# Gate and up products of a mixture-of-experts layer, turned round: 32 rows of tokens stationary on four column tiles

## The chip, the cores and the metric

One core of one Trainium2 chip. The metric is the device time of one execution in microseconds (us). The engines are PE (TensorE matmul; PEld is its weight load), DVE (VectorE), ACT (ScalarE), POOL (GpSimd) and SP (SyncE, which here only issues DMAs).

## What is computed

One layer of a bidirectional encoder over 768 tokens (256 of a prompt, 512 of a sample): a mixing part, then a hierarchical mixture of experts, then a gated embedding. The change is in the experts. There are 16 of them, each token goes to two, and the kernel keeps f32 throughout.

```
for e in range(N_EXPERTS):                       # 16; t is (768, 1024)
    hdn = jax.nn.silu(t @ w1[e]) * (t @ w3[e])   # 1024 -> 512, gate and up
    out = out + gate[:, e:e + 1] * (hdn @ w2[e]) # 512 -> 1024, down
```

## The kernel before

The program is written by hand, one stream of instructions for each engine, tied together by semaphores (`wait_ge`, `then_inc`); a wait holds up everything behind it on its engine. After the mixing part and the routing it runs sixteen rounds, one for each expert (and further ones for experts that get more than 160 tokens; in this run there are none). Round r handles the tokens of expert r, up to `CAP` = 160 rows; their number is a value in `table`. Rounds of even and odd number (`par` 0 and 1) use different slots of the weight ring and different buffers; rounds 0 and 1 are written out, the others stand in a loop of two.

*Weights.* SP loads three blocks of 2 MB for a round (`load_expert`): gate and up as (128, 8, 512) with the 1024 inputs on the partitions, and down. The slots of gate and up are loaded anew when `gu_full` says that the round two before is done with them, the slot of down when the down products are (`yhi_full`, `thi_full`).

*Tokens.* POOL gathers the rows of a round with five indirect DMAs. DVE turns them (`turn_rows`, L1809, five 32-row transposes of 128x256) into `xT`, inputs on the partitions, tokens along the row. It does so one round ahead.

*Gate and up* (`hidden`, L1035). For each of four slices f of 128 hidden units, eight products over the 1024 inputs for gate and eight for up: a 128x128 block of the weights is stationary, the tokens (n = 128, or 160 where there are more than 128) move. Hidden units so land on the partitions, tokens along the row. The slices go in two halves: f = 0, 1 into banks 0 and 1, f = 2, 3 into banks 2 and 3; each half raises `gu_full`.

*The hidden values.* For each half ACT takes SiLU of 160 columns of two slices (`silu_half`, L1358), DVE multiplies by up (`hid_half`, L1871 for the first 128 tokens, L1872 for the other 32), ACT rounds a copy to the high part (`hid_high_half`, L1364, L1366), DVE subtracts to get the low part (L1874, L1876).

*Down* (`down`, L1044 to L1046). Products in f32r, three for each slice and output half: high x high, high x low, low x high. Output half j goes to bank 6 + j. The first two slices are multiplied when half 0 of the hidden values is there, the other two after half 1. The split of the down weights into high and low is made in the round itself: ACT copies eight pieces of 128x512 (`down_high`, L1373), DVE subtracts eight (`split_down`, L1883). Rounds of more than 128 rows have a `further_down` (L1053, L1056) for the other 32, into banks 4 and 5.

*Output* (`y_out`). DVE copies bank 6 and the further rows (L1889, L1892, L1894, L1896), ACT copies bank 7 and bank 5 (L1380, L1389) and issues the stores (L1385 for 96 rows where there are at most `FEW` = 96, L1387 for 128, then L1395 or L1397).

The order on each engine in a round: PE gate/up, down, further down; ACT `down_high`, half 0, half 1, `y_out`; DVE `split_down`, half 0, `turn_rows` of the next round, half 1, `y_out`. Ahead of the rounds DVE clears columns 128 to 159 of banks 0 to 3 (L1814).

Elsewhere PE uses tiles of the array at one place: the gates of the recurrent part (`gate_quarter`, L845) are f32 products of 64x64 on the four quarters of the array, with 512 or 256 moving columns.

Of the kernel before, what the change touches and what calls it, by code (L numbers as in the profile page):

```python
# [27 lines left out]
P = 128  # L28
# [12 lines left out]
DE = 512  # L41
# [13 lines left out]
CLASSES = (128, 160)  # L55
# [8 lines left out]
def hybrid_encoder_kernel(nc, x_prompt, x_sample, p_prompt, p_sample, g_mix, w_in, conv_w, conv_b, lru_w_a,  # L64
# [13 lines left out]
    with ExitStack() as ctx:  # L78
# [130 lines left out]
        silu = regR[:, 0:F4 * CAP].rearrange("p (f s) -> p f s", f=F4)  # L209
# [66 lines left out]
        gu_full, silu_done, hid_done = sem("gu_full"), sem("silu_done"), sem("hid_done")  # L276
        hid_raw, hid_high = sem("hid_raw"), sem("hid_high")
        more_raw, more_high, more_done = sem("more_raw"), sem("more_high"), sem("more_done")
# [204 lines left out]
        def _(sp):  # L483
# [85 lines left out]
            with sp.Fori(1, NE // 2) as i:  # L569
                for par in range(2):  # L570

                    done = 2 * i + par - 1
                    gu, down = [(gu_full, 2 * done)], [(yhi_full, done), (thi_full, done)]
                    load_expert(par, 2 * i + par, (gu, gu, down))
            sp.wait_ge(routed, 1)
            more = sp.value_load(table[0:1, T_NUM:T_NUM + 1], min_val=0, max_val=MAX_OVER)
            with sp.If(more > 0):
                with sp.Fori(0, more) as j:
                    e = sp.value_load(table[0:1, bass.ds(j + T_EXP, 1)], min_val=0, max_val=NE - 1)
                    gu, down = [(gu_full, 2 * (NE + j))], [(yhi_full, NE + j), (thi_full, NE + j)]  # L580
# [5 lines left out]
            sp.wait_ge(gu_full, 2 * (NE - 1))  # L586
            for a, s in enumerate((1, 2)):
# [177 lines left out]
        def _(pe):  # L765
# [273 lines left out]
            def down(out, par, j, chunks):  # L1039

                for f in chunks:
# [17 lines left out]
            def by_size(count, body, sizes=CLASSES):  # L1059

                if len(sizes) == 1:
                    body(sizes[0])
                    return
                low = sizes[:len(sizes) // 2]
                with pe.If(count < low[-1] + 1):
                    by_size(count, body, low)
                with pe.Else():
                    by_size(count, body, sizes[len(low):])

            def one_round(r, par, loads, prev_hidden):  # L1070
# [32 lines left out]
                with pe.Else():  # L1103
                    pe.wait_ge(more_done, 2 * r + 2)
# [14 lines left out]
            pe.wait_ge(banks_cleared, 5)  # L1119
# [68 lines left out]
        def _(act):  # L1188
# [165 lines left out]
            def silu_half(r, half, first):  # L1354
                act.wait_ge(gu_full, 2 * r + half + 1)
                if not first:
                    act.wait_ge(hid_done, 2 * r - 1 + half)
                nc.scalar.activation(silu[:, 2 * half:2 * half + 2, :],  # L1358
                                     bank[2 * half][:, :].rearrange("p (f s) -> p f s", f=2)[:, :, 0:CAP], ACT.Silu).then_inc(silu_done, 1)

            def hid_high_half(r, half):
                two = slice(2 * half, 2 * half + 2)
                act.wait_ge(hid_raw, 2 * r + half + 1)
                nc.scalar.activation(hid_hi[:, two, :], hid[:, two, :], ACT.Copy).then_inc(hid_high, 1)  # L1364
                act.wait_ge(more_raw, 2 * r + half + 1)
                nc.scalar.activation(more_hi[:, two, :], more_hid[:, two, :], ACT.Copy).then_inc(more_high, 1)  # L1366
# [32 lines left out]
            def main_round(i, par, first):  # L1399
                r = 2 * i + par  # L1400
                down_high(par, 16 * (before[moe_slots(par)[2]] + 1 + i))
                silu_half(r, 0, first)
                hid_high_half(r, 0)
                silu_half(r, 1, first)
                hid_high_half(r, 1)
# [16 lines left out]
            with act.If(more > 0):  # L1422
                with act.Fori(0, more) as j:
                    down_high(0, 16 * (before[moe_slots(0)[2]] + 1 + NE // 2 + j))
                    silu_half(NE + j, 0, False)
# [599 lines left out]
```

## Time and profile before

| | us |
|---|---|
| median of 3 runs (lowest to highest) | 719.11 (718.66 to 720.58) |
| the profiled execution, its time | 718.94 |
| its span, first to last instruction | 717.2 |
| PE busy | 688.1 (96%) |
| DVE busy | 460.5 (64%) |
| ACT busy | 301.6 (42%) |
| POOL busy | 172.3 (24%) |
| mean granted clock of TensorE | 0.991 |

The profile is of one execution. Its page gives the busy time of each engine, the chain of work that ended last (followed back from the last instruction, at each step to what released it), the costliest groups of instructions and the DMA issues; the trace behind it can be asked for the timeline of a stretch, for one line's instructions, and for busy time and granted clock by stretch. Matmuls are pipelined: the time of one in a timeline is its latency, and the distance from start to start is its price in a stream. A line of the timeline can merge several instructions of a kind (x128), and the matmuls of an f32 product are two records.

### The profile page before, as it was taken

Reading aid. Unit: us, or ns where it says so; the run is one execution under the profiler, and the core shown is the slowest. Engines: PE = TensorE matmul, PEld = TensorE weight load, DVE = VectorE, ACT = ScalarE, POOL = GpSimd, SP = SyncE. Lnnn points to the kernel's source line nnn. Section 1 sums busy time; section 2 is a strip of 40 time slices with the busy share of each in tenths; the row PEclk is TensorE's granted clock in tenths of the full one; section 3 lists DMA queues with packets and bytes.
Section 4 is the critical chain, followed back from the end, with each engine's and each line's share of the span. In section 5 each row is a group of like instructions: output and inputs, shape, how many; then the busy total and the mean of one; then the engine's idle time right before and its main releaser. Section 6 shows DMA issues by size and latency. Waiting matters only on the chain.

```text
span 717.2 us, 11839 instructions
## 1 busy us (share of the span) xinstructions
PE 688.1 (96%) x4352; PEld 594.0 (83%) x4353; DVE 460.5 (64%) x835; ACT 301.6 (42%) x550; POOL 172.3 (24%) x218
## 2 busy tenths in 40 slices
PE   6999999999999987999999999999999999989996
PEld 4987777688788856899998988999999999758885
DVE  5863998795654578655653553666665656687664
ACT  6608768672502232423441331334334333284243
POOL 4475110042001006221122202221122220046320
PEclk9999999999999998999999999999999999999999
DMA  9927974402215174978998686789999999363302
GB/s 319 302 59 248 273 193 162 177 0 104 103 57 237 59 294 155 401 295 326 380 353 315 218 371 251 284 337 353 373 392 364 345 315 386 138 206 118 118 29 89
DMA packets 51106, 170.32 MB, mean 237 GB/s; under 512 B 8585, under 2 KB 20393, under 8 KB 46970
## 3 DMA queue, kind: packets, MB, share of 16 engines
q1 hardware_dynamic: 42096, 143.10, 54.0%
q0 software_dynamic: 5424, 14.77, 6.5%
q10 hardware_dynamic: 3546, 11.91, 4.2%
q8 instruction: 26, 0.43, 0.2%
q14 instruction: 14, 0.11, 0.0%
HBM read 144.14 MB, written 24.05 MB: 234 GB/s over the span
## 4 chain that ended last, share of the span: by engine, by line
PE 87%; DVE 6%; ACT 3%; issue 1%; DMA 1%; POOL 0%; ACTq 0%; POOLq 0%; DVEq 0%
PE bank L797 35%; PE bank L1035 32%; PE bank L1044 4%; PE bank L1045 4%; PE bank L1046 4%; PE bank L777 2%; PE bank L845 1%; PE bank L1056 1%; PE bank L1053 1%; PE bank L785 1%; DMA regT<-y_scratch,slots 1%; DVE regX_r L1643 1%; ACT regR L1198 1%; PE bank L769 1%; PE bank L969 0%
## 5 line engine op out<-in xcount | busy, mean ns | idle before, releaser
L797 PE MATMUL bank<-ring_r,regT_r 128*128 128x512 f32 (+1 forms) x648 | 161.5, 384 | 1.6 <-ACT regR L1198 1.6
L797 PEld LDWEIGHTS bank<-ring_r,regT_r 128*128 128x128 f32 x648 | 117.5, 188 | 25.9 <-issue 3.4
L688 POOL DMA_INDIRECT regT<-n_scratch,idsi x80 | 75.1, 938 | 238.2 <-DVE regT L1809 106.5
L1035 PEld LDWEIGHTS bank<-regT,ring 128*128 128x128 f32 x1024 | 123.6, 194 | 2.7 <-issue 2.1
L1035 PE MATMUL bank<-regT,ring 128*128 128x128 f32 (+1 forms) x1024 | 123.9, 284 | 1.9 <-issue 1.9
L1035 PEld LDWEIGHTS bank<-regN,ring 128*128 128x128 f32 x1024 | 121.7, 191 | 0.7
L1035 PE MATMUL bank<-regN,ring 128*128 128x128 f32 (+1 forms) x1024 | 121.8, 281 | 0.0
L797 PE MATMUL bank<-regT_r,ring_r 128*128 128x256 f32 (+1 forms) x256 | 65.0, 343 | 2.1 <-POOL ring_r L653 2.1
L641 POOL TENSOR_SCALAR small<-small 128x1 f32<-128x1 f32 (+1 forms) x26 | 10.0, 384 | 181.7 <-ACT regN L1194 97.4
L797 PEld LDWEIGHTS bank<-regT_r,ring_r 128*128 128x128 f32 x256 | 45.3, 195 | 7.5 <-DVE h_r L1527 2.2
L1045 PE MATMUL bank<-ring_r,regR_r 128*128 128x512 f32 x128 | 49.9, 390 | 0.0
L1358 ACT ACTIVATE regR<-bank 128x320 f32<-128x320 f32 x32 | 13.8, 431 | 78.9 <-PE bank L1035 78.9
L1194 ACT ACTIVATE regN<-h 128x1024 f32<-128x1024 f32 x23 | 24.3, 1059 | 52.4 <-DVE h L1656 32.1
L797 PE MATMUL bank<-h_r,ring_r 128*128 128x512 f32 (+1 forms) x128 | 43.7, 342 | 0.0
L1883 DVE TENSOR_TENSOR ring_r<-ring,wsT_r 128x512 fp32r<-128x512 f32 x32 | 20.7, 689 | 29.1 <-ACT wsT_r L1373 29.1
L797 PE MATMUL bank<-ring_r,h_r 128*128 128x512 f32 x96 | 37.4, 389 | 0.0
L1380 ACT ACTIVATE regN<-bank 128x512 f32<-128x512 f32 x16 | 9.6, 598 | 63.5 <-PE bank L1046 63.5
L1871 DVE TENSOR_TENSOR regR<-regR,bank 128x256 f32<-128x256 f32 x32 | 13.4, 420 | 34.8 <-ACT regR L1358 34.4
L1373 ACT ACTIVATE wsT_r<-ring 128x512 fp32r<-128x512 f32 x32 | 18.4, 622 | 37.1 <-issue 22.5
L1889 DVE COPY regN<-bank 128x512 f32<-128x512 f32 x16 | 11.1, 692 | 34.6 <-PE bank L1046 34.6
L797 PE MATMUL bank<-ring_r 128*128 128x512 f32 x96 | 30.4, 398 | 1.2 <-DVE regX_r L1643 1.2
L470 POOL TENSOR_TENSOR ring_r<-ring,ring_r 128x1024 fp32r<-128x1024 f32 x12 | 28.9, 2446 | 6.9 <-ACT ring_r L462 6.9
(331 smaller groups left out, 1189.1 us busy)
## 6 DMA issues: line engine op xcount, KB each, us to landing
ring<-in_w_exp_down SPq DMA_DIRECT2D x16, 2048.0 KB, 14.6
ring<-in_w_exp_gate SPq DMA_DIRECT2D x16, 2048.0 KB, 8.4
ring<-in_w_exp_up SPq DMA_DIRECT2D x16, 2048.0 KB, 14.3
ring<-in_w_in SPq DMA_DIRECT2D x3, 2048.0 KB, 12.0
y_scratch<-zeros SPq DMA_DIRECT2D x4, 1408.0 KB, 12.6
y_scratch<-regN ACTq DMA_DIRECT2D x11, 384.0 KB
h<-in_x_sample SPq DMA_DIRECT2D x8, 512.0 KB, 9.7
y_scratch<-zeros SPq DMA_DIRECT2D x4, 1024.0 KB, 10.7
```

The costliest lines, as they stand in the source:

```text
L470: engine.tensor_tensor(ringR[:, lo, c], ring[:, lo, c], ringR[:, hi, c].bitcast(F32), ALU.subtract).then_inc(lo_ready[unit], 1)
L688: nc.gpsimd.indirect_dma_start(moe["xq", par][0:n, a, :], None, quarters, bass.IndirectOffsetOnAxis(ap=ids[0:n, :], axis=0)).then_inc(gath ...
L777: q = nc.tensor.transpose(ps(name)[:src.shape[1], at:at + n], src, ident[0:n, 0:n])
L797: q = nc.tensor.matmul(out, a[i], b[j], start=(k == n == 0), stop=(k == len(terms) - 1 and n == 2))
L1035: q = nc.tensor.matmul(bank[b][:, col:col + n], slot3(s)[:, k, f * P:(f + 1) * P], moe["xT", par][:, k, 0:n], start=(k == 0), stop=(k == K ...
L1044: nc.tensor.matmul(out[:, :], x_high, high, start=(f == 0), stop=False)
L1045: nc.tensor.matmul(out[:, :], x_high, low, start=False, stop=False)
L1046: q = nc.tensor.matmul(out[:, :], x_low, high, start=False, stop=(f == F4 - 1))
L1194: nc.scalar.activation(ntok[:, i, :], h[:, i, :], ACT.Square, accum_out=dst).then_inc(done, 1)
L1358: nc.scalar.activation(silu[:, 2 * half:2 * half + 2, :], bank[2 * half][:, :].rearrange("p (f s) -> p f s", f=2)[:, :, 0:CAP], ACT.Silu). ...
L1373: nc.scalar.activation(down_hi[f][j], down_part(par, f, j), ACT.Copy).then_inc(down_high_done, 1)
L1883: V.tensor_tensor(down_low(par, f, j), down_part(par, f, j), down_hi[f][j].bitcast(F32), ALU.subtract).then_inc(down_low_done, 1)
```

## The change

Gate and up are turned round. For each group `a` of 32 token rows, the tokens are stationary, 32 columns of them, and the weights move: 128 hidden units of gate and the same 128 of up, 256 columns in one product (`group`). The four slices f go to four column tiles of the array, 32 columns each (`tile_position=(0, 32 f)`), so that slice f lands on partitions 32f to 32f+31 of PSUM, tokens on the partitions and hidden units along the row. A round of at most 96 rows makes three groups, up to 128 four, else five; the fourth and fifth have semaphores of their own (`fourth_full`, `fifth_full`), which PE raises without work where a group is left out. Groups 0 and 1 and groups 2 and 3 share a bank each, and banks alternate between rounds (0 and 1 in even ones, 2 and 3 in odd ones; group 4 uses bank 4), so PE no longer waits for the hidden values of the round before ahead of gate/up.

Since the result has the tokens on the partitions, the hidden values must be turned for down: after SiLU and the multiply, two transposes by DVE for each pair of groups, then the high and low parts as before, by token columns. The steps are in pairs (groups 0 and 1, then 2 and 3) and a rest (group 4). On ACT the order is SiLU of pair 0, high part of pair 0, SiLU of pair 1, SiLU of the rest, high part of pair 1, high part of the rest; on DVE `split_down`, pair 0, `turn_rows`, pair 1, the rest, `y_out`. Down waits for both pairs and then makes all of bank 6, then all of bank 7. The four memsets go. The hidden units are taken in the order p k for the down weights too (a load of down is now "(p k)" as that of gate and up).

```diff
             def load_weights(s, src, e, waits):
...
-                if src is w_exp_down:
-                    sp.dma_start(ring[:, s, :].rearrange("p (k n) -> p k n", k=F4), w.rearrange("(k p) n -> p k n", p=P)).then_inc(ring_in[s], 16)
-                else:
-                    sp.dma_start(slot3(s), w.rearrange("(p k) n -> p k n", p=P)).then_inc(ring_in[s], 16)
+                dst = ring[:, s, :].rearrange("p (k n) -> p k n", k=F4) if src is w_exp_down else slot3(s)
+                sp.dma_start(dst, w.rearrange("(p k) n -> p k n", p=P)).then_inc(ring_in[s], 16)
...
-                    gu, down = [(gu_full, 2 * done)], [(yhi_full, done), (thi_full, done)]
+                    gu, down = [(gu_full, 2 * done), (fourth_full, done), (fifth_full, done)], [(yhi_full, done), (thi_full, done)]
...
-            def hidden(f, par, n):
-                sg, su, _ = moe_slots(par)
-                half, col = f // 2, (f % 2) * 256
-                for b, s in ((2 * half, sg), (2 * half + 1, su)):
-                    for k in range(KD):
-                        q = nc.tensor.matmul(bank[b][:, col:col + n], slot3(s)[:, k, f * P:(f + 1) * P], moe["xT", par][:, k, 0:n],
-                                             start=(k == 0), stop=(k == KD - 1))
+            def group_psum(par, a):
+                b = bank[4] if a == 4 else bank[2 * par + a // 2]
+                return b[:, (a % 2) * 2 * P:(a % 2 + 1) * 2 * P].rearrange("p (g j) -> p g j", g=2)
+
+            def group(a, par):
+                sg = moe_slots(par)[0]
+                out = group_psum(par, a)
+                for k in range(KD):
+                    for f in range(F4):
+                        lo = QROWS * f
+                        q = nc.tensor.matmul(out[lo:lo + QROWS], moe["xT", par][:, k, a * QROWS:(a + 1) * QROWS],
+                                             ring[:, sg:sg + 2, k * DE + f * P:k * DE + (f + 1) * P],
+                                             start=(k == 0), stop=(k == KD - 1), tile_position=(0, lo))
                 return q
...
-                for half in range(2):
-                    if prev_hidden is not None:
-                        pe.wait_ge(hid_done, 2 * prev_hidden + half + 1)
-
-                    def body(n, half=half):
-                        hidden(2 * half, par, n)
-                        hidden(2 * half + 1, par, n).then_inc(gu_full, 1)
-                    by_size(count, body)
+                group(0, par)
+                group(1, par).then_inc(gu_full, 1)
+                group(2, par).then_inc(gu_full, 1)
+                with pe.If(count < FEW + 1):
+                    pe.sem_inc(fourth_full, 1)
+                    pe.sem_inc(fifth_full, 1)
+                with pe.Else():
+                    group(3, par).then_inc(fourth_full, 1)
+                    with pe.If(count < P + 1):
+                        pe.sem_inc(fifth_full, 1)
+                    with pe.Else():
+                        if prev_hidden is not None:
+                            pe.wait_ge(ylo_drained, 2 * r)
+                        group(4, par).then_inc(fifth_full, 1)
...
-                for half in range(2):
-                    pe.wait_ge(hid_done, 2 * r + half + 1)
-                    for j in range(2):
-                        q = down(bank[6 + j], par, j, (2 * half, 2 * half + 1))
-                        if half == 1:
-                            q.then_inc((ylo_full, yhi_full)[j], 1)
+                pe.wait_ge(hid_done, 3 * r + 2)
+                down(bank[6], par, 0).then_inc(ylo_full, 1)
+                down(bank[7], par, 1).then_inc(yhi_full, 1)
...
+            def silu_more(r, first):
+                act.wait_ge(fifth_full, r + 1)
+                if not first:
+                    act.wait_ge(hid_turned, 3 * r)
+                nc.scalar.activation(silu[:, 4, :], bank[4][:, 0:P], ACT.Silu).then_inc(silu_done, 1)
...
+            def take_hidden(r, par, first):
+                for half in range(2):
+                    silu_pair(r, par, half, first)
+                    if half == 1:
+                        silu_more(r, first)
+                    hid_high_pair(r, half)
+                hid_high_more(r)
...
-            for b in range(4):
-                V.memset(bank[b][:, :].rearrange("p (f s) -> p f s", f=2)[:, :, CLASSES[0]:CAP], 0.0).then_inc(banks_cleared, 1)
...
+            def hid_pair(r, par, half):
+                dve.wait_ge(silu_done, 3 * r + half + 1)
+                two = slice(2 * half, 2 * half + 2)
+                tokens = slice(2 * half * QROWS, 2 * (half + 1) * QROWS)
+                up = bank[2 * par + half][:, :].rearrange("p (a g j) -> p a g j", a=2, g=2)[:, :, 1, :]
+                V.tensor_tensor(silu[:, two, :], silu[:, two, :], up, ALU.mult).then_inc(hid_raw, 1)
+                dve.wait_ge(hid_raw, 3 * r + half + 1)
+                for a in (2 * half, 2 * half + 1):
+                    q = V.transpose(hid[:, :, a * QROWS:(a + 1) * QROWS], silu[:, a, :].rearrange("p (j c) -> p c j", c=F4))
+                q.then_inc(hid_turned, 1)
+                dve.wait_ge(hid_high, 3 * r + half + 1)
+                V.tensor_tensor(hid_lo[:, :, tokens], hid[:, :, tokens], hid_hi[:, :, tokens].bitcast(F32), ALU.subtract).then_inc(hid_done, 1)
...
-                hid_half(r, 0)
+                hid_pair(r, par, 0)
                 turn_rows(1 - par, 16 * QG * (i + 1))
-                hid_half(r, 1)
+                hid_pair(r, par, 1)
+                hid_more(r)
```

## Rows read from the trace of the kernel before

**Rows 1.** The page, busy time, share of the span and instructions of each engine.
```profile
PE 688.1 (96%) x4352; PEld 594.0 (83%) x4353; DVE 460.5 (64%) x835; ACT 301.6 (42%) x550; POOL 172.3 (24%) x218
```

**Rows 2.** The chain in order of time: start us, us, engine and line, instructions.
```profile
299.87 17.39 PE bank L1035 x128
...
326.38 14.29 PE bank L1035 x128
346.14 14.29 PE bank L1035 x128
```

**Rows 3.** The page, DMA issues: output stores, count, KB each.
```profile
y_scratch<-regN ACTq DMA_DIRECT2D x11, 384.0 KB
...
y_scratch<-regN ACTq DMA_DIRECT2D x5, 512.0 KB
...
y_scratch<-regN ACTq DMA_DIRECT2D x4, 128.0 KB
```

**Rows 4.** Line 1387 (stores of 128 rows): duration ns, first and last start us.
```profile
L1387 ACTq DMA_DIRECT2D y_scratch<-regN x5: 362/367/367, 323.6 to 584.7; - x5
```

**Rows 5.** Timeline of one round: start us, us, engine, line, operation [idle before <-releaser].
```profile
484.75 14.45 PE L1035 MATMUL bank<-regN,ring 128*128 128x128 f32 x128
...
488.94 1.15 ACT L1373 ACTIVATE wsT_r<-ring 128x512 fp32r<-128x512 f32 x2 [1.87 <-issue]
...
494.54 0.42 DVE L1871 TENSOR_TENSOR regR<-regR,bank 128x256 f32<-128x256 f32 x1
...
494.99 0.42 ACT L1364 ACTIVATE regR_r<-regR 128x256 fp32r<-128x256 f32 x1 [1.46 <-DVE regR L1871]
...
495.44 0.42 DVE L1874 TENSOR_TENSOR regR_r<-regR,regR_r 128x256 fp32r<-128x256 f32 x1 [0.35 <-ACT regR_r L1364]
...
495.92 2.75 DVE L1809 STREAM_TRANSPOSE regT<-regT 128x256 f32<-128x256 f32 x5
...
498.96 0.48 PE L1044 MATMUL bank<-wsT_r,regR_r 128*128 128x512 f32 x1
...
499.24 0.44 ACT L1358 ACTIVATE regR<-bank 128x320 f32<-128x320 f32 x1 [3.68 <-PE bank L1035]
...
504.50 1.72 PE L1035 MATMUL bank<-regT,ring 128*128 128x128 f32 x14
```

**Rows 6.** The same view, a round of over 128 rows.
```profile
418.73 17.55 PE L1035 MATMUL bank<-regT,ring 128*128 128x160 f32 x128
...
421.51 1.15 ACT L1373 ACTIVATE wsT_r<-ring 128x512 fp32r<-128x512 f32 x2 [1.99 <-issue]
...
436.01 0.51 PE L1044 MATMUL bank<-wsT_r,regR_r 128*128 128x512 f32 x1
```

**Rows 7.** The same view, PE alone, the gates' tiles (line 845).
```profile
81.16 0.38 PE L845 MATMUL bank<-regX,ring 64*64 64x256 f32 x2
...
81.59 0.59 PE L845 MATMUL bank<-regX,ring 64*64 64x512 f32 x2
```

**Rows 8.** The same view, first round.
```profile
291.25 0.42 DVE L1871 TENSOR_TENSOR regR<-regR,bank 128x256 f32<-128x256 f32 x1 [0.41 <-ACT regR L1358]
...
299.71 0.97 PE L1035 MATMUL bank<-regN,ring 128*128 128x160 f32 x6
```

**Rows 9.** The chain in order of time, between routing and the first round.
```profile
274.17 0.34 DVE bank L1814 x4
```

**Rows 10.** By stretch: length, busy PE, PEld, DVE, ACT, POOL; PEclk; DMA share, GB/s.
```profile
635.00:637.00 2.00, 0.27 (x1) 0.00 (x0) 1.85 (x2) 1.54 (x4) 0.76 (x1) 1.00 1.00 356
...
274.50:275.00 0.50, 0.50 (x5) 0.43 (x4) 0.43 (x2) 0.23 (x1) 0.50 (x1) 0.50 0.00 0
...
281.00:281.50 0.50, 0.50 (x5) 0.50 (x5) 0.43 (x3) 0.00 (x0) 0.31 (x1) 0.79 0.50 172
```

**Rows 11.** Timeline, PE alone, ahead of the first round.
```profile
272.93 1.13 PE L1024 MATMUL bank<-ident,regT 128*128 128x128 f32 x8 [2.11 <-issue]
...
277.00 5.27 PE L1035 MATMUL bank<-regT,ring 128*128 128x128 f32 x27 [1.94 <-issue]
```

More of the change, by code:

```diff
@@ L275, in hybrid_encoder_kernel @@
         t_full, t_drained = sem("t_full"), sem("t_drained")
-        gu_full, silu_done, hid_done = sem("gu_full"), sem("silu_done"), sem("hid_done")
-        hid_raw, hid_high = sem("hid_raw"), sem("hid_high")
-        more_raw, more_high, more_done = sem("more_raw"), sem("more_high"), sem("more_done")
+        gu_full, fourth_full, fifth_full = sem("gu_full"), sem("fourth_full"), sem("fifth_full")
+        silu_done, hid_raw, hid_turned, hid_high, hid_done = (sem(x) for x in ("silu_done", "hid_raw", "hid_turned", "hid_high", "hid_done"))
         y2_part, y2_summed = sem("y2_part"), sem("y2_summed")
@@ L586, in _ @@
             sp.wait_ge(gu_full, 2 * (NE - 1))
+            sp.wait_ge(fourth_full, NE - 1)
+            sp.wait_ge(fifth_full, NE - 1)
             for a, s in enumerate((1, 2)):
@@ L1057, in further_down @@
                 return q
[L1059 to L1068, printed above, removed]
             def one_round(r, par, loads, prev_hidden):
@@ L1103, in one_round @@
                 with pe.Else():
-                    pe.wait_ge(more_done, 2 * r + 2)
+                    pe.wait_ge(hid_done, 3 * r + 3)
                     further_down(bank[4], par, 0).then_inc(tlo_full, 1)
@@ L1352, in turned, with silu_pair, hid_high_pair, hid_high_more @@
                                          b[:, 0:KD * CAP2].rearrange("p (k s) -> p k s", k=KD), ACT.Copy).then_inc(t_drained, 1)
-            def silu_half(r, half, first):
+            def silu_pair(r, par, half, first):
                 act.wait_ge(gu_full, 2 * r + half + 1)
+                if half == 1:
+                    act.wait_ge(fourth_full, r + 1)
                 if not first:
-                    act.wait_ge(hid_done, 2 * r - 1 + half)
+                    act.wait_ge(hid_turned, 3 * r - 2 + half)
                 nc.scalar.activation(silu[:, 2 * half:2 * half + 2, :],
[L1359 to L1366, printed above, removed]
+                                     bank[2 * par + half][:, :].rearrange("p (a g j) -> p a g j", a=2, g=2)[:, :, 0, :], ACT.Silu).then_inc(silu_done, 1)
+            def silu_more(r, first):
[3 more added lines that the diff above has]
+                nc.scalar.activation(silu[:, 4, :], bank[4][:, 0:P], ACT.Silu).then_inc(silu_done, 1)
+            def hid_high_pair(r, half):
+                tokens = slice(2 * half * QROWS, 2 * (half + 1) * QROWS)
+                act.wait_ge(hid_turned, 3 * r + half + 1)
+                nc.scalar.activation(hid_hi[:, :, tokens], hid[:, :, tokens], ACT.Copy).then_inc(hid_high, 1)
+            def hid_high_more(r):
+                act.wait_ge(hid_turned, 3 * r + 3)
+                nc.scalar.activation(more_hi, more_hid, ACT.Copy).then_inc(hid_high, 1)
+            def take_hidden(r, par, first):
+                for half in range(2):
+                    silu_pair(r, par, half, first)
+                    if half == 1:
+                        silu_more(r, first)
+                    hid_high_pair(r, half)
+                hid_high_more(r)
             def down_high(par, loads):
@@ L1401, in main_round @@
                 down_high(par, 16 * (before[moe_slots(par)[2]] + 1 + i))
[L1402 to L1405, printed above, removed]
+                take_hidden(r, par, first)
                 y_out(r, par, first, None if isinstance(i, int) else 32 * i)
@@ L1863, in _, with hid_more @@
             dve.sem_inc(slots_ready, 1)
-            def hid_half(r, half):
-                dve.wait_ge(silu_done, 2 * r + half + 1)
+            def hid_pair(r, par, half):
+                dve.wait_ge(silu_done, 3 * r + half + 1)
                 two = slice(2 * half, 2 * half + 2)
-                up = bank[2 * half + 1][:, :].rearrange("p (f s) -> p f s", f=2)
-                V.tensor_tensor(hid[:, two, :], silu[:, two, 0:P], up[:, :, 0:P], ALU.mult).then_inc(hid_raw, 1)
-                V.tensor_tensor(more_hid[:, two, :], silu[:, two, P:CAP], up[:, :, P:CAP], ALU.mult).then_inc(more_raw, 1)
-                dve.wait_ge(hid_high, 2 * r + half + 1)
-                V.tensor_tensor(hid_lo[:, two, :], hid[:, two, :], hid_hi[:, two, :].bitcast(F32), ALU.subtract).then_inc(hid_done, 1)
-                dve.wait_ge(more_high, 2 * r + half + 1)
-                V.tensor_tensor(more_lo[:, two, :], more_hid[:, two, :], more_hi[:, two, :].bitcast(F32), ALU.subtract).then_inc(more_done, 1)
+                tokens = slice(2 * half * QROWS, 2 * (half + 1) * QROWS)
+                up = bank[2 * par + half][:, :].rearrange("p (a g j) -> p a g j", a=2, g=2)[:, :, 1, :]
[6 more added lines that the diff above has]
+                V.tensor_tensor(hid_lo[:, :, tokens], hid[:, :, tokens], hid_hi[:, :, tokens].bitcast(F32), ALU.subtract).then_inc(hid_done, 1)
+            def hid_more(r):
+                dve.wait_ge(silu_done, 3 * r + 3)
+                V.tensor_tensor(silu[:, 4, :], silu[:, 4, :], bank[4][:, P:2 * P], ALU.mult).then_inc(hid_raw, 1)
+                dve.wait_ge(hid_raw, 3 * r + 3)
+                V.transpose(more_hid, silu[:, 4, :].rearrange("p (j c) -> p c j", c=F4)).then_inc(hid_turned, 1)
+                dve.wait_ge(hid_high, 3 * r + 3)
+                V.tensor_tensor(more_lo, more_hid, more_hi.bitcast(F32), ALU.subtract).then_inc(hid_done, 1)
             def split_down(r, par):
@@ L1923, in _ @@
                     turn_rows(0, 16 * QG * (NE // 2 + 1 + j))
-                    hid_half(NE + j, 0)
-                    hid_half(NE + j, 1)
+                    hid_pair(NE + j, 0, 0)
+                    hid_pair(NE + j, 0, 1)
+                    hid_more(NE + j)
                     y_out(NE + j, 0, 32 * (NE // 2 + j))
```

16 lines of the change are left out of this document (6 added, 10 removed).

## The prediction

> **What bounds it now.** The page first: PE is busy 96% of the span and carries 87% of the chain that ended last [rows 1]; the sum is made against this execution (718.94 us, span 717.2), which is the 719.11 median within 0.02%. PE's share says that PE is full, not what ends a round, so next the chain in order of time over the sixteen expert rounds [rows 2]: the gate/up block L1035 is 17.39 us long in a round of over 128 rows and 14.29 in the others, and blocks start 26.51 and 19.76 apart. The stores say how many there are of each kind: eleven rounds store 384 KB (96 rows of 4 KB), five more, four of them with rows past 128 [rows 3]. So r1, r4, r5 and r6 have over 128 rows, r13 97 to 128 (its store is the last of the five, issued at 584.7) [rows 4], eleven at most 96.
>
> Then one plain round in the timeline of all engines [rows 5]; T is its start, 484.75. PE runs without a break: gate/up to 498.96, 24 down products to 504.50, 19.75 us. Under it lies a second chain, serial and nearly as long: only when the down products of the round before are done can ACT drain and store them, and it starts `down_high` at 488.94 (T+4.19; the idle time in front of it is its own issue). DVE's first hidden multiply, queued behind the eighth `split_down`, starts at 494.54 (T+9.79), though half 0 of gate/up was there long before; and `turn_rows` stands between the halves (495.92, 2.75). Half 0 is ready before PE wants it, and half 1, whose SiLU starts at 499.24, is made while PE runs the first half's twelve down products. What the reader should see: PE is the bound by a small margin, and the chain ACT output, down_high, split, hidden does not start earlier if gate/up gets shorter.
>
> **What the change does to PE.** Gate/up goes from 64 products of 128 or 160 columns to 32 products of 256 columns per group of 32 rows. An f32 product is two instructions (128 records per block). Four 32-column tiles of all 128 rows at once are nowhere in the trace. The nearest row is the gates' 64x64 tiles, four of them, two on the same partitions: a step of eight 256-column f32 instructions takes 81.16 to 81.59, 0.43 us or 53 ns each [rows 7]. Without any overlap the price is that of the block, 14.29/128 = 112 ns per 128 columns, 223 per 256. I take 53, the only row with tiles: a group is 64 x 53.4 = 3.42 us. Three are 10.25, four 13.67, five 17.1. So PE sheds 4.04 us in eleven rounds, 0.6 in r13, 0.3 in four. Switching the array between tile shapes I put at 0.1 ahead of group 0. The weight loads double in number or more but lie beside products, as the gates' do.
>
> **What it does to the path.** Down now waits for both pairs (`hid_done`, 3r+2) before its first product, so the half that lay under twelve products is exposed; behind that wait on PE stand all 24 products and the next round's gate/up. A pair costs on DVE and ACT, by [rows 5]: multiply 0.42, semaphore 0.03, two transposes, 0.03, ACT copy 0.42, 0.03, subtract 0.42. The transposes: a 128x256 one costs 2.75/5 = 0.55 back to back; a 128x128 one costs between half of that and all of it, so two are 0.55 to 1.10; I take 0.60, as nothing else in that row looks like a fixed cost. A pair is 1.95. The extra 32 rows leave the main pair (SiLU, copy and transpose of their own) and lie behind it on DVE, beside the down products.
>
> *Plain round:* pair 0 from T+9.79 to T+11.74; turn_rows to T+14.49; pair 1 to T+16.44; down starts at T+16.49; the 24 products up to the next block take 504.50-498.96 = 5.54; next T at 22.03 against 19.75, +2.25 rounded. The 4 us taken off PE appear as a gap: PE is idle from T+10.35 to T+16.49, 6.1 us (2.7 in r13). Nine rounds (r3, r8 to r15): +20.2.
> *r2 and r7*, which follow a long round: there ACT reaches `down_high` at 421.51-418.73 = T+2.78 [rows 6], 1.41 earlier, since part of the output is drained during the further products. 20.6 against 19.76, twice +0.85: +1.7; gap 4.7.
> *Four long rounds:* PE ends. Group 5 ends at 418.73+17.2 = 435.9, where down now starts at 436.01 [rows 6]. The wait added on ACT bites here: `silu_more` waits for the fifth group and `hid_high_pair` of pair 1 is queued behind it. Then 0.3 to ACT's start (499.24-498.96), SiLU on 128x128 0.30 (between a quarter and all of the 0.42 of 128x256), copy 0.45, subtract 0.45, 0.05: down at 437.46, +1.45 each, 5.8 in all. `hid_more` (about 1.3) hides under 5.54 of down.
> *r0:* the first hidden multiply is at 291.25 [rows 8]; the four memsets that go are 0.34 of the chain [rows 9]. 290.91 + 1.95 + 2.75 + 1.95 + 0.05 + 5.54 = 303.15, with 0.16 for its turn_rows, which was slower; against 299.71: +3.6.
> Sum at full clock: 20.2 + 1.7 + 5.8 + 3.6 = +31.3.
> Priced at nothing: the down block read in longer runs (`(p k)`; ACT is not waiting for its load at 488.94, the idle time there is issue); SP's two further waits (the gate/up slots come free no later in a round than now, and a round is longer, which covers the loads; without that cover a load's landing would show as PE waiting at a block's start); POOL's gathers, which start 0.6 later in a round and are wanted a round after. Bank 6 is full 2.7 us before the end of down and not 1.4, so DVE's first output copy moves up, but ACT's chain to `down_high` hangs on bank 7, the last.
>
> **The clock.** From 274.5 to 275 the granted clock is 0.50 (the 1.2 GHz level); before it PE had been idle 2.11 us and then did transposes only; products start at 277.00 and the clock is back at 281.2 (0.79 is the mean of 281.0 to 281.5) [rows 10, 11]. An idle stretch of some 2 us in 635 to 637 left it at 1.00 [rows 10]. The gaps of 6.1 us (8.4 in r0) are longer than anything the rounds have now, and I expect a fall in each. Price: from 277.0 to 281.2 at half rate loses 2.1 us, all on the path, as the down products come right behind the gap (bounds: nothing, and 2.77 if half of 5.54 is lost). Gate/up has 6 us to spare. Nine rounds (r0, r3, r8 to r12, r14, r15), and one of r2 and r7: 10 x 2.1 = 21. Total +52.3: 718.94 + 52.3 = **771 us**.
>
> **Rivals.** *The clock holds through the gaps:* the sum without 21, **750 us**. For it: gaps of 2 us left the clock alone; against: that stretch at 274.5.
> *The tiles overlap less.* The rounds up to 96 rows don't feel it until a group takes (14.49-0.75-0.1)/3 = 4.5 us, for DVE is not free before; the long rounds pay fivefold at once and r13 after 0.1. With two tiles at a time (107 ns, 6.83 a group) the plain round is 20.6 + 2.78 (wait to SiLU, SiLU, pair) + 5.54 = 28.9, +9.2 in eleven; r13 +16; long rounds +18.5: some +190, **910 us**. For it: four tiles on the same 128 rows are not shown. Against: the gates' tiles do share rows in twos.
> The Trainium skill, "TensorE: Matmul & The Clock Gate", Part 3 (packing small matmuls), gives 2.38x for three 32-column tiles, not 3x; no run here shows that yet. Taken as an estimate for four, a group would be 4.3 us: nothing more in the short rounds, whose gap shrinks to 3.4 and might keep its clock, 3.7 in r13, 4.4 in each long one, 774 us with a fall in r0 alone.
> *Faster: the second chain is not serial.* If ACT's drain and `down_high` moved ahead with bank 6's earlier end, so far that pair 0 and turn_rows were done when group 2 ends, PE would set the round: 10.35 + 2.78 + 5.54 = 18.67, -1.08 in eleven; r13 22.1, +2.3; long rounds +5.8: **715 us**. It decides at `down_high` starting 2.2 us earlier after the end of down (T+2.0) for a draw in a plain round. Against: ACT's steps from 485 to 488.9 are its own copies and stores, and bank 7 is as late as before.
> *It does nothing:* the gap could equal the gain only if a pair cost 0.8; one with five steps of 0.4 doesn't. 719 us.
>
> **Chances.** Forecast (serial chain and falling clock) 0.60; clock holds 0.20; tiles overlap in part 0.08; two at a time 0.05; faster 0.05; nothing 0.02. Range: low, no falls and cheaper hops, 747; high, eleven falls at 2.77 (30.5), transposes at 1.10 a pair (1.0 a round, 12), 718.94+31.3+42 = 792. It holds the first three cases, less their tails. A measurement of this kernel tells about 0.3% (2.2 us) from no change: faster 0.05, same 0.02, slower 0.93.
>
> **What would show it.** Block starts 22 us apart at full clock, 24 with falls, in plain rounds; PE idle 6 us ahead of L1044, ended by DVE's subtract; a group of 3.4 us; `down_high` still 4.2 us after the end of down; clock 0.50 over the start of the down products; transposes of 0.3 each. Wrong would be: DVE idle while PE works on gate/up (the tiles), a period of under 20 (the chain), a clock of 1.00 throughout (750).

## The result, and the profile after

The changed kernel takes 777.08 us (median of 4, 776.03 to 777.77), the one before 718.88 beside it: a ratio of 1.080, 95% interval 1.078 to 1.083. It is slower by 58 us. The forecast was 771, slower, with a range of 747 to 792. The profiled execution has a span of 776.0 us against 717.2, and a mean granted clock of 0.937 against 0.991.

The page's rows on the engines and on the chain that ended last show where the time went. What [rows 1] gave as 96% is now 87%: PE is busy only 10 us less, though eleven gate/up blocks are nearly 4 us shorter each, as products at the lower clock count for longer; and it stands still where it did not before. The chain's line of the kernel before comes last.

```profile
PE 677.7 (87%) x5952; PEld 487.4 (63%) x5953; DVE 487.0 (63%) x879; ACT 301.7 (39%) x550; POOL 174.4 (22%) x218
...
PE 67%; DVE 16%; ACT 11%; issue 4%; ACTq 2%; POOL 0%; DMA 0%; POOLq 0%; DVEq 0%
...
PE 87%; DVE 6%; ACT 3%; issue 1%; DMA 1%; POOL 0%; ACTq 0%; POOLq 0%; DVEq 0%
```

The list of waits on PE (who waited for whom: us in total, times, longest):

```profile
PE bank L1051 <- DVE regR_r L1887: 70.6, 16, 7.8
```

L1051 is the first product of down, L1887 the subtract that ends a pair: sixteen waits, one in each round, 70.6 us together. In the chain that ended last PE's share has gone from 87% to 67%, and DVE and ACT carry 27%, where they had 9%.

One plain round in the timeline of all engines, the counterpart of [rows 5] (start us, us, engine, line, operation, idle time before and what ended it). It starts at 535.57:

```profile
535.57 10.57 PE L1041 MATMUL bank<-ring,regT 128*32 128x256 f32 x192
...
539.80 1.15 ACT L1390 ACTIVATE wsT_r<-ring 128x512 fp32r<-128x512 f32 x2 [2.10 <-issue]
...
545.40 0.42 DVE L1881 TENSOR_TENSOR regR<-regR,bank 128x256 f32<-128x256 f32 x1
545.86 0.69 DVE L1884 STREAM_TRANSPOSE regR<-regR 128x128 f32<-128x128 f32 x2
...
546.58 0.42 ACT L1371 ACTIVATE regR_r<-regR 128x256 fp32r<-128x256 f32 x1 [2.24 <-DVE regR L1884]
...
547.03 0.42 DVE L1887 TENSOR_TENSOR regR_r<-regR,regR_r 128x256 fp32r<-128x256 f32 x1 [0.48 <-ACT regR_r L1371]
...
547.37 2.69 DVE L1820 STREAM_TRANSPOSE regN<-regT 128x256 f32<-128x256 f32 x5
549.99 0.38 DVE L1881 TENSOR_TENSOR regR<-regR,bank 128x256 f32<-128x256 f32 x1
...
551.57 0.42 DVE L1887 TENSOR_TENSOR regR_r<-regR,regR_r 128x256 fp32r<-128x256 f32 x1 [0.48 <-ACT regR_r L1371]
...
552.05 0.79 PE L1051 MATMUL bank<-wsT_r,regR_r 128*128 128x512 f32 x1 [5.92 <-DVE regR_r L1887]
...
559.50 0.85 PE L1041 MATMUL bank<-ring,regN 128*32 128x256 f32 x12
```

Three groups take 10.57 us with the last latency in it, where the block of [rows 5] took 14.45. `down_high` starts at T+4.23 (T is the start of the round), where it did before; DVE reaches pair 0 at T+9.83, then pair 0, turn_rows and pair 1 follow one another without a hole, and down starts at T+16.48. The next round starts at T+23.93, in [rows 5] at T+19.75.

The clock of the same stretch (as in [rows 10]: length, busy PE, PEld, DVE, ACT, POOL; PEclk; DMA share, GB/s):

```profile
546.00:549.00 3.00, 0.13 (x4) 0.00 (x0) 2.52 (x7) 0.85 (x3) 0.00 (x0) 1.00 0.58 131
549.00:551.00 2.00, 0.00 (x0) 0.00 (x0) 1.97 (x6) 0.00 (x0) 0.66 (x1) 0.53 1.02 434
551.00:555.00 4.00, 2.95 (x7) 2.38 (x8) 1.41 (x5) 0.73 (x2) 3.08 (x4) 0.50 1.00 428
555.00:557.00 2.00, 2.00 (x8) 1.59 (x8) 0.01 (x1) 0.00 (x0) 1.27 (x2) 0.76 0.99 422
```

In this gap the granted clock falls to 0.50, the lower level of 1.2 GHz, and it stays there until down has run for some 4 us.

### The profile page after: what moved, and what is told of

Same layout as the page of the kernel before. It is cut to its first block, busy times and chain, and to the rows that moved or that the text cites. A ratio compares the mean times of both kernels' runs of the same rounds, so it can differ in the third digit from the quotient of the medians.

```text
span 776.0 us, 15168 instructions
## 1 busy us (share of the span) xinstructions
PE 677.7 (87%) x5952; PEld 487.4 (63%) x5953; DVE 487.0 (63%) x879; ACT 301.7 (39%) x550; POOL 174.4 (22%) x218
## 4 chain that ended last, share of the span: by engine, by line
PE 67%; DVE 16%; ACT 11%; issue 4%; ACTq 2%; POOL 0%; DMA 0%; POOLq 0%; DVEq 0%
PE bank L795 33%; PE bank L1041 11%; PE bank L1051 5%; PE bank L1052 5%; PE bank L1053 5%; PE bank L775 2%; ACT regX_r L1390 2%; DVE regR L1884 2%; DVE regN L1820 2%; DVE regT L1820 2%; ACT regR_r L1371 1%; ACT wsT_r L1390 1%; PE bank L843 1%; DVE regR L1881 1%; DVE regR_r L1887 1%
## 5 line engine op out<-in xcount | busy, mean ns | idle before, releaser
L1041 PE MATMUL bank<-ring,regT 128*32 128x256 f32 x1792 | 101.0, 387 | 1.2 <-ACT regT L1350 1.2
L1041 PE MATMUL bank<-ring,regN 128*32 128x256 f32 x1856 | 101.8, 379 | 0.0
L1041 PEld LDWEIGHTS bank<-ring,regN 128*32 128x32 f32 x1856 | 59.5, 110 | 41.4 <-issue 2.9
L1041 PEld LDWEIGHTS bank<-ring,regT 128*32 128x32 f32 x1792 | 58.8, 112 | 42.3 <-issue 5.2
L1051 PE MATMUL bank<-wsT_r,regR_r 128*128 128x512 f32 x32 | 17.3, 541 | 70.6 <-DVE regR_r L1887 70.6
L1052 PE MATMUL bank<-ring_r,regR_r 128*128 128x512 f32 x128 | 58.9, 460 | 0.0
L1051 PEld LDWEIGHTS bank<-wsT_r,regR_r 128*128 128x128 f32 x32 | 7.2, 224 | 79.0 <-DVE regR_r L1887 68.2
L1908 DVE COPY regN<-bank 128x512 f32<-128x512 f32 x16 | 11.1, 692 | 52.3 <-PE bank L1053 52.3
L1371 ACT ACTIVATE regR_r<-regR 128x256 fp32r<-128x256 f32 x32 | 13.3, 415 | 71.6 <-DVE regR L1884 71.6
L1915 DVE TENSOR_TENSOR regN<-bank,regN 32x512 f32<-32x512 f32 x16 | 10.9, 682 | 37.8 <-ACT regN L1406 37.8
L1052 PEld LDWEIGHTS bank<-ring_r,regR_r 128*128 128x128 f32 x128 | 29.7, 232 | 6.4
## 6 DMA issues: line engine op xcount, KB each, us to landing
ring<-in_w_exp_up SPq DMA_DIRECT2D x16, 2048.0 KB, 13.3
ring<-in_w_in SPq DMA_DIRECT2D x3, 2048.0 KB, 10.3
```

The lines of the kernel that those rows point to most:

```text
L1041: q = nc.tensor.matmul(out[lo:lo + QROWS], moe["xT", par][:, k, a * QROWS:(a + 1) * QROWS], ring[:, sg:sg + 2, k * DE + f * P:k * DE + (f ...
L1051: nc.tensor.matmul(out[:, :], x_high, high, start=(f == 0), stop=False)
L1052: nc.tensor.matmul(out[:, :], x_high, low, start=False, stop=False)
L1371: nc.scalar.activation(hid_hi[:, :, tokens], hid[:, :, tokens], ACT.Copy).then_inc(hid_high, 1)
```

## Experiments

All times stand beside runs of the kernel before on the same chip (719.1 to 719.5 us in these); a ratio is to that kernel, with its 95% interval.

### A third more gate/up work

```diff
-                with pe.If(count < FEW + 1):
-                    pe.sem_inc(fourth_full, 1)
-                    pe.sem_inc(fifth_full, 1)
-                with pe.Else():
-                    group(3, par).then_inc(fourth_full, 1)
+                group(3, par).then_inc(fourth_full, 1)
```

> The changed kernel with group 3 made in every round, also in the eleven rounds of at most 96 rows that don't need it: a third more gate/up work on PE there, 3.5 us. Serial chain: it lies in the gap and costs nothing: 777 us within 3, unless the shorter gap (2.4 us) keeps the clock, then down to 756. Rival, PE's work sets the round: 777 + 11 x 3.5 = 815 us.

777.94 us, ratio 1.082 (1.080 to 1.084): the same as the changed kernel. PE alone in a plain round of the timeline, then the clock in the gap and over the start of its down products:

```profile
513.24 14.02 PE L1041 MATMUL bank<-ring,regN 128*32 128x256 f32 x256
529.92 0.50 PE L1051 MATMUL bank<-wsT_r,regR_r 128*128 128x512 f32 x1 [2.66 <-DVE regR_r L1883]
```

```profile
527.30:529.90 2.60, 0.00 (x0) 0.00 (x0) 1.96 (x6) 0.97 (x3) 1.61 (x2) 1.00 0.62 126
...
531.00:534.30 3.30, 3.30 (x9) 2.63 (x8) 0.17 (x1) 0.00 (x0) 2.26 (x3) 0.50 1.01 432
```

Eleven times 3.45 us of work more, 38 us, and down still starts at T+16.68, ended by the same subtract. What PE saves in gate/up is worth nothing in this order. With four groups the two paths have just met: in this round `turn_rows` ends at 527.70, and SiLU of pair 1, which waits for the fourth group, at 527.79; more work on PE than this would have shown. The gap is 2.66 us, and the clock falls all the same, in each of the eleven rounds r2, r3 and r7 to r15. In the round shown it is still at 1.00 through the gap and falls 1.0 us after down has begun.

### `turn_rows` behind the pairs

```diff
                 hid_pair(r, par, 0)
-                turn_rows(1 - par, 16 * QG * (i + 1))
                 hid_pair(r, par, 1)
                 hid_more(r)
+                turn_rows(1 - par, 16 * QG * (i + 1))
```

> The changed kernel with turn_rows moved on DVE from between the two pairs to behind the rest; nothing else. Serial chain: down starts 2.7 us earlier in the twelve rounds of at most 128 rows, at T+13.7, the long rounds stay (PE ends there): 777 - 32 = 745 us if the clock still falls in a gap of 3.1 us, 722 if it holds. Rival, PE or its tiles set the round: 777 or more, with down starting where it does now.

747.17 us, ratio 1.039 (1.037 to 1.041). A plain round of the timeline (PE and DVE), then the clock in three stretches, behind the gaps of r2, r7 and r8:

```profile
540.93 10.57 PE L1041 MATMUL bank<-ring,regN 128*32 128x256 f32 x192
...
554.71 0.68 PE L1051 MATMUL bank<-wsT_r,regR_r 128*128 128x512 f32 x1 [3.21 <-DVE regR_r L1887]
555.88 2.79 DVE L1820 STREAM_TRANSPOSE regT<-regT 128x256 f32<-128x256 f32 x5
...
561.96 1.29 PE L1041 MATMUL bank<-ring,regT 128*32 128x256 f32 x20
```

```profile
343.30:350.00 6.70, 6.16 (x15) 4.80 (x16) 4.54 (x10) 0.33 (x2) 1.67 (x2) 0.50 0.96 403
...
470.80:476.00 5.20, 5.20 (x23) 4.27 (x24) 4.79 (x10) 0.31 (x1) 0.82 (x1) 1.00 1.00 425
490.40:495.00 4.60, 4.58 (x14) 3.71 (x15) 3.64 (x9) 0.31 (x1) 0.33 (x1) 0.67 1.01 435
```

Down starts at T+13.78, 2.7 us earlier, and the round takes 21.03: the 2.7 us that left DVE's path left the round whole. (In r9 and r14, where the lower clock lasts longer, the round takes 22.3 and 22.4.) So the wait is a chain of DVE steps and not the tiles. (r13, which makes four groups, stays at T+16.68: there pair 1 waits for the fourth group.) After a gap of 2.74 us in r7 the clock held; with the same gap of 2.74 us in r2, and one of 3.35 in r8, it fell.

### The rest behind pair 1 on ACT

```diff
                 for half in range(2):
                     silu_pair(r, par, half, first)
-                    if half == 1:
-                        silu_more(r, first)
                     hid_high_pair(r, half)
+                silu_more(r, first)
                 hid_high_more(r)
```

> The changed kernel with SiLU of the rest (silu_more, which waits for group 4) moved on ACT behind the high part of pair 1. Serial chain with the wait I named: in the four rounds of over 128 rows pair 1 is done while group 4 runs, down starts 1.2 to 1.4 us earlier, right behind group 4, and nothing changes elsewhere: 777 - 5 = 772 us (770 to 774). Rival, the long rounds lose their 1.5 us to switching tiles or to slower groups: 777.

771.46 us, ratio 1.072 (1.071 to 1.074): 5.6 us back. A long round of the changed kernel (PE, ACT and DVE), then PE in the same round of this one:

```profile
409.73 17.47 PE L1041 MATMUL bank<-ring,regN 128*32 128x256 f32 x320
...
427.27 0.28 ACT L1366 ACTIVATE regR<-bank 128x128 f32<-128x128 f32 x1 [2.99 <-PE bank L1041]
427.44 0.41 ACT L1371 ACTIVATE regR_r<-regR 128x256 fp32r<-128x256 f32 x1
427.88 0.43 DVE L1887 TENSOR_TENSOR regR_r<-regR,regR_r 128x256 fp32r<-128x256 f32 x1 [2.39 <-ACT regR_r L1371]
...
428.36 0.50 PE L1051 MATMUL bank<-wsT_r,regR_r 128*128 128x512 f32 x1 [1.16 <-DVE regR_r L1887]
```

```profile
405.96 17.47 PE L1041 MATMUL bank<-ring,regN 128*32 128x256 f32 x320
423.37 0.50 PE L1051 MATMUL bank<-wsT_r,regR_r 128*128 128x512 f32 x1
```

In the changed kernel the high part of pair 1 (L1371) stands behind SiLU of the rest (L1366), which waits for group 5, and DVE waits 2.39 us for it. Without that down follows gate/up at once. The four long rounds lost 1.2 us each to an order on ACT and not to the tiles. They now take 26.75 us against 26.50 in the kernel before; where that 0.25 comes from was not looked into.

### Work on PE in the gap, in two forms

The first try: f32 products of the identity by itself behind the last group, into a bank that is free, 44 instruction pairs (in outline; rounds of 97 to 128 rows make 10 of them behind the fourth group).

```diff
                 with pe.If(count < FEW + 1):
                     pe.sem_inc(fourth_full, 1)
                     pe.sem_inc(fifth_full, 1)
+                    fill(22, par)     # matmul(bank[2 * (1 - par)][:, 0:P], ident[:], ident[:]), 22 times
                 with pe.Else():
...
```

> The changed kernel with work added on PE only: 22 f32 products of 128x128x128 of the identity (223 ns each, 4.9 us) behind group 2 in rounds of at most 96 rows, 10 (2.2 us) behind group 3 in the round of 97 to 128, into a bank that is free. Serial chain and falling clock (my theory): down cannot start earlier for it, but PE does not stand still, so the clock stays at 1.00 over the down products and each of the twelve rounds gives back some 1.9 us, less 0.8 in r2 and r7 where the filler outlasts the gap: 777 - 21 = 755 us (751 to 760), block starts 22.0 us apart. Rival, the down products are slower for another reason than the clock (tile switching, operands): they stay at 7.5 us and the time at 777.

810.96 us, ratio 1.128 (1.123 to 1.133): neither. The waits on PE of this run, and a plain round (DVE and PE):

```profile
PE bank L1041 <- issue: 22.3, 14, 5.1
PE bank L1051 <- issue: 14.0, 8, 3.5
```

```profile
593.58 5.18 PE L1068 MATMUL bank<-ident 128*128 128x128 f32 x44
...
599.00 0.47 DVE L1893 TENSOR_TENSOR regR_r<-regR,regR_r 128x256 fp32r<-128x256 f32 x1 [0.48 <-ACT regR_r L1377]
...
602.24 0.49 PE L1051 MATMUL bank<-wsT_r,regR_r 128*128 128x512 f32 x1 [3.48 <-issue]
```

Pair 1 is done at 599.47, but down starts at 602.24: PE waits 36 us in the run for nothing that another engine does ("issue"). My reading was that PE had not got its next instructions: behind the filler it jumps over the branch of groups 3 and 4. The second form puts the same time into 12 pairs (in outline):

```diff
-                    nc.tensor.matmul(bank[2 * (1 - par)][:, 0:P], ident[:], ident[:], start=True, stop=True)   # 22 times
+                    nc.tensor.matmul(bank[2 * (1 - par)][:, :], ident[:], gB[:, 0:512], start=True, stop=True) # 6 times
```

> As e1_fill, with the filler in few wide products: 6 of 128x128x512 in f32 (853 ns each, 5.1 us, 12 instruction pairs in place of 44) behind group 2 in rounds of at most 96 rows, 3 behind group 3 in the round of 97 to 128. New theory for e1_fill: its 44 pairs kept PE's instruction stream from reaching the jump over the branch of groups 3 and 4 before the array ran dry, so that PE stood still behind the filler for 3 us, waiting for its own instructions. With 12 pairs the jump is reached while the array still has 5 us of work: no such wait, the clock holds, 777 - 21 = 755 us (751 to 762). Rival, filler on PE takes something else from the round (a port of the memory, the operands' path), so that DVE, ACT or the tiles become slower: about 800 again. Rival, the clock is not what makes down slow: 777.

757.63 us, ratio 1.053 (1.052 to 1.055). A plain round on PE in the timeline, then the clock over the start of its down products:

```profile
525.48 10.57 PE L1041 MATMUL bank<-ring,regT 128*32 128x256 f32 x192
535.97 5.42 PE L1068 MATMUL bank<-gB,ident 128*128 128x512 f32 x12
542.08 0.50 PE L1051 MATMUL bank<-wsT_r,regR_r 128*128 128x512 f32 x1 [0.69 <-DVE regR_r L1893]
```

```profile
543.00:548.00 5.00, 5.00 (x26) 3.80 (x28) 2.25 (x4) 0.05 (x2) 2.63 (x3) 1.00 1.02 431
```

Down starts at T+16.60, as late as before, but at the full clock, and the plain rounds take 22.1 to 22.3 us. Work added to PE makes the kernel 19.5 us faster, so that much of the loss is the clock. That the first form suffered from its instruction stream is borne out by this one, not shown directly.

### Another order, and what it is worth

`down_high` and `split_down` of the next round right behind the down products, `turn_rows` behind the rest, the rest behind pair 1 (in outline):

```diff
 # ACT, a round
+    take_hidden(r, par, first)
+    act.wait_ge(yhi_full, r + 1)
+    act.wait_ge(thi_full, r + 1)
+    down_high(1 - par, ...)          # of the next round
     y_out(r, par, ...)
 # DVE, a round
-    split_down(r, par)
     hid_pair(r, par, 0)
     hid_pair(r, par, 1)
     hid_more(r)
+    turn_rows(1 - par, ...)
     y_out(r, par, ...)               # split_down(r + 1) inside, ahead of the wait for bank 5
```

> The changed kernel in another order on ACT and DVE: down_high and split_down of the next round come right behind the down products, ahead of the drain of bank 7 and the stores; turn_rows behind the rest; SiLU of the rest behind pair 1's high part. Serial chain: down_high starts at T+0.3 and not T+4.2, pair 0 is bound by ACT at T+8.9, pair 1 by group 2 (T+10.6) and ends at T+13.0; plain rounds take 18.7 us at full clock, r13 22.1, long rounds 25.9. With a clock that falls in the gap of 2.7 us as it did in e3_four, 1.8 more in twelve rounds: 777 - 46 = 731 us; if it holds 709. Rival, the path goes over PE's jump, the loads (19 us a round is 331 GB/s) or the gathers: 745 or more.

734.36 us, ratio 1.022 (1.019 to 1.026). Plain rounds take 20.5 us: down starts at T+13.3 (pair 1 was expected to end at T+13.0), behind a gap of 2.74 us. The clock falls in that gap or up to 0.6 us behind it, except in r7. Then the same with three wide fillers in the gap:

```diff
...
+                    fill(3, par)     # wide, in rounds of at most 128 rows
...
```

> e6_all_order with 3 wide filler products (2.6 us) behind the last group of rounds of at most 128 rows. If falling clock is what e6 loses, twelve rounds give back 1.8 us each: 709 us (704 to 715), 1.4% less than the kernel before. Rival, the filler delays down (jump or queue): e6's time or more.

718.81 us, ratio 0.999 (0.998 to 1.000): 15.6 us faster by work added to PE, but 10 us short of what I expected. A plain round:

```profile
486.68 10.57 PE L1041 MATMUL bank<-ring,regN 128*32 128x256 f32 x192
497.17 2.84 PE L1068 MATMUL bank<-gB,ident 128*128 128x512 f32 x6
500.00 0.50 PE L1051 MATMUL bank<-wsT_r,regR_r 128*128 128x512 f32 x1
...
505.68 0.64 PE L1041 MATMUL bank<-ring,regT 128*32 128x256 f32 x8
```

19.00 us instead of the 18.7 expected, and the long rounds take 26.75 instead of 25.9 (26.5 in the kernel before): gate/up in five groups ends no sooner than the old block did. And r0 takes 27.0 us against 22.7. Its gap is longer than the filler; that was tried by itself (7 fillers in r0):

```diff
-                    fill(3, par)
+                    fill(7 if prev_hidden is None else 3, par)
```

> e7_all_fill with 7 wide filler products instead of 3 in round 0 alone, whose gap is 3.4 us longer than the others' (waiting for the routing and for ACT's table load). Falling clock: round 0's down products, 8.5 us in e7_all_fill, come to 5.7, 718.8 - 2.8 = 716 us. Rival, the clock of round 0 was low for the start and not for the gap: 718.8.

716.08 us, ratio 0.996 (0.994 to 0.997), as expected: r0 takes 24.8. Last, groups 2 and 3 as units of their own, so that in a round of at most 96 rows down waits for three groups only and takes 96 rows:

```diff
...
+                    ready(2)                                   # hid_done of groups 0, 1 and 2
+                    down(bank[6], par, 0, FEW).then_inc(ylo_full, 1)
+                    down(bank[7], par, 1, FEW).then_inc(yhi_full, 1)
...
```

> e9_r0 with group 2 and group 3 as units of their own (group 3 in bank 5), so that in rounds of at most 96 rows down waits for groups 0 to 2 alone and takes 96 rows; 2 wide fillers. If what is left of PE's loss is the exposed chain behind the last group, it falls from 2.8 us (256 columns, two transposes) to 2.0 (128 columns, one transpose, by e7_all_fill's durations of the rest), so down starts at T+12.4 in place of 13.3 and eleven rounds and r13 give 0.9 us each: 716 - 11 = 705 us (702 to 710). Rival, ACT or DVE get too many small steps (two more of each kind in every round), or PE's jumps are seen: 716 or more.

712.35 us, ratio 0.991 (0.989 to 0.993): 0.9% faster than the kernel before, by less than expected (705). PE in the timeline, the start of r1 and a plain round:

```profile
303.88 19.16 PE L1042 MATMUL bank<-ring,regN 128*32 128x256 f32 x320 [2.86 <-issue]
...
485.33 10.57 PE L1042 MATMUL bank<-ring,regN 128*32 128x256 f32 x192
...
497.81 0.47 PE L1052 MATMUL bank<-wsT_r,regR_r 128*96 128x512 f32 x1
```

Down starts at T+12.48 (expected 12.4), the plain round takes 18.18, 0.8 less than in e7_all_fill. Of the missing 7 us some 4 lie in r0 and r1: 2.86 us of "issue" ahead of r1, and a block of 19.16 in r1 where the other long rounds take 17.47. That PE comes through its longer program for the first time there is my reading and was not tested.

## Why the prediction held, point by point

*The second chain is serial and sets the round: right.* Forecast T+16.49 for the start of down, measured T+16.48 (552.05-535.57) in the round shown and 16.35 to 16.49 in the eight plain rounds. `down_high` at T+4.19, measured 4.23; a pair 1.95, measured 1.97 (545.40 to 547.37). That it fits to the hundredth is luck: two transposes take 0.69 and not 0.60, and `turn_rows` 2.62 (547.37 to 549.99) and not 2.75, and these cancel. e3_four (more PE work, no cost) and e2_turn_last (less DVE work ahead of pair 1, and down earlier by all of it in plain rounds) tell it from PE as the bound.

*The tiles overlap fully: right.* From three groups (192 instructions, 10.57 us) to five (320, 17.47) the block grows by 53.9 ns an instruction, forecast 53.4. The rivals of tiles that overlap in part, or two at a time, fall. Most of their chance could have been taken away beforehand: that four 32-column tiles of all 128 rows are nowhere in the trace, and that the gates are the one place with tiles, was wrong. The router's products of the kernel before (`route_parts`, L933) are such tiles:

```profile
226.34 0.64 PE L933 MATMUL bank<-regR,wr 128*32 128x128 f32 x16
```

Sixteen instructions, four steps of four tiles, take 0.64 us, and one alone lasts 0.27. Three steps of four in 0.37 us are an estimate of 31 ns for an instruction of 128 columns; without tiles it costs 112, with two tiles at a time it would be 56.

The Trainium skill, "TensorE: Matmul & The Clock Gate", Part 3 (packing small matmuls), gives 2.38x for three 32-column tiles. By this trace it doesn't carry over to this stream: a product of 256 columns costs 223 ns by the old block and 53.9 here, 4.1 times less with four tiles, and the measurement decides.

*The clock falls for the gaps: right in kind, short in number.* I put 10 falls at 2.1 us. There were 12, one in each of the rounds of at most 128 rows. By the time from the start of down to the next round, less the 5.68 us that it takes in e7_all_fill at full clock, they cost 1.6 to 2.4 each, 23 together. e1b_fill_wide gave back 19.5 of it. I had left out r13, as its gap is 2.7 us, and counted one of r2 and r7 (4.3 and 4.1 us measured); in all three it fell, in r7 and r13 0.5 and 0.1 us after down had begun.

*The long rounds: right.* Forecast +1.45, measured 28.0 against 26.5; e5_rest_last shows that 1.2 of it is ACT's order, as the prediction had it.

*r0:* forecast +3.6 and a fall of 2.1, measured 29.02 against 22.71, +6.3. The 0.34 us that the prediction gave back for the four memsets did not show: the first multiply starts at 291.69, against 291.25 before and 290.91 forecast.

*What the sum lacked.* The profiles differ by 58.8 us, against 52.3 forecast. Of these 0.4 lie ahead of r0, 51.6 in r0 to r14, and 3.8 from the start of r15 to the transposes that follow the rounds. The other 3 us lie behind that point, in a place where I had looked for nothing. PE and the clock in the tail of the changed kernel, then PE in the kernel before:

```profile
693.27 1.97 PE L775 MATMUL bank<-ident,h 128*128 128x128 f32 x8 [3.29 <-DVE h L1968]
695.03 3.62 PE L967 MATMUL bank<-ring,regX 128*128 128x512 f32 x4
...
692.60:699.20 6.60, 5.93 (x14) 3.77 (x15) 4.53 (x6) 4.52 (x8) 2.37 (x2) 0.50 0.74 250
```

```profile
637.47 1.09 PE L777 MATMUL bank<-ident,h 128*128 128x128 f32 x8 [2.19 <-DVE h L1947]
638.39 1.88 PE L969 MATMUL bank<-ring,regX 128*128 128x512 f32 x4
```

The embedding products that fill PE's wait for DVE's second add of gathered rows (L1968; L1947 before) start 0.7 us behind the last down product, where it was 2.0, and so end earlier beside that wait. The gap in front of the transposes grows from 2.19 to 3.29 us, and the clock falls once more: twice the time for the same twelve products.

The term that was mis-sized is the number of falls, 13 for 10, some 26 us for 21. Most of the rest is small change on the path: the 0.4 ahead of r0, 0.4 in r0, and 0.14 in each plain round, as down and the step to the next block take 5.68 us at full clock (e7_all_fill) against 5.54. Why they do no run shows; the 0.1 that the prediction put for a switch between tile shapes came from no row either.

*Faster, as a rival:* its mechanism, the second chain moved ahead, was built as e6_all_order. Without the clock it would have been 715 by the prediction; e7_all_fill, which holds the clock, is at 718.8.

## What to carry to other kernels

Before a step on the busiest engine is made shorter, read what each of its successors waits for: here a chain of drain, split, transposes and copies through ACT and DVE ran beside PE's own work and had to end before down, at T+16.5 where gate/up now ends at T+10.6, and the whole gain of 4 us a round became a gap. A gap on TensorE can then be paid a second time in clock, behind it and on the path, as here in twelve rounds. If the shorter step is wanted, the order of the other engines has to be changed with it (a step for the next round ahead of the drain of this one, work that nobody waits for behind the work that PE waits for), and a little idle work in the gap can pay.

## What the runs showed of the hardware that I had not expected

The granted clock fell for gaps of 2.7 us too, not only for those of 6: in e3_four for each of eleven gaps of 2.66 us. In r2 and r3 of that run it fell within the gap, in r7 to r15 only 0.5 to 1.2 us after down had begun, with PE at work again. Nor is it a matter of the gap's length alone: in r7 of e2_turn_last and of e6_all_order the clock held through a gap of 2.74 us, and for gaps of the same 2.74 us it fell in r2 of e2_turn_last, which like r7 follows a long round, and in r8 of e6_all_order. What decides between them no run here shows.

PE can stand still with no other engine to wait for. In e1_fill such waits, marked "issue", come to 36 us, in e8_units to 2.86 ahead of r1. My reading, not shown, is that too little time is queued on the array while PE jumps over a branch: such waits came with 44 filler pairs of some 0.12 us each, and not with 12 of some 0.45 us. The Trainium skill, "Runtime: NRT & Kernel Launch", Instruction fetch mechanics, says that a taken branch whose target is not in the window that is held makes the engine wait until the target has been fetched. The waits marked "issue" agree with that, but no run here shows the fetch itself.

Loads of the down weights, which now come in runs four times as long, land in 8.8 us instead of 14.6 (median). With the same runs it is 10.3 in e3_four and 11.0 in e7_all_fill; how much of the gain is due to the runs, and how much to what else is under way at the time, was not tested. The lists of waits name none of PE or ACT for these loads, before or after.
